# A two-layer diffusion backbone with experts: the combine spread over four engines, a norm in pairs of tiles, overflow rows turned earlier, loads held

**Profile.** How to read it: one execution, slowest core, us unless ns; L and a number is a source line. 1 busy time by engine, 2 the same in 40 slices (tenths; PEclk the granted TensorE clock), 3 DMA queues, 4 the chain that set the end, 5 groups by cost and what they waited for, 6 DMA issues and landing times.

```text
span 1819.8 us, 23831 instructions
## 1 busy us (share of the span) xinstructions
PE 1526.8 (84%) x9857; PEld 893.6 (49%) x9857; DVE 634.0 (35%) x1308; ACT 297.8 (16%) x649; POOL 176.2 (10%) x170
## 2 busy tenths in 40 slices
PE   3999888899999985999999629886889984988782
PEld 1445558744444343666665325553864434544441
DVE  1444674853203162010100064477474124111013
ACT  1243211144010000000000022520023000000001
POOL 1004200122000000000000020220012000000000
PEclk8999998999999986999999859998899996999886
DMA  9651215111316777999999441231313376999994
GB/s 337 261 216 43 87 35 186 48 46 44 102 34 209 303 321 289 380 388 390 389 386 345 157 161 47 77 99 35 105 47 114 94 267 260 383 385 397 393 397 148
DMA packets 117665, 382.39 MB, mean 210 GB/s; under 512 B 37838, under 2 KB 42086, under 8 KB 102710
## 3 DMA queue, kind: packets, MB, share of 16 engines
q1 hardware_dynamic: 101318, 343.92, 50.9%
q0 software_dynamic: 7440, 24.88, 4.3%
q10 hardware_dynamic: 8800, 12.07, 1.8%
HBM read 355.59 MB, written 25.23 MB: 209 GB/s over the span
## 4 chain that ended last, share of the span: by engine, by line
PE 65%; DMA 13%; DVE 11%; SPq 6%; ACT 2%; issue 2%; ACTq 0%; POOL 0%; DVEq 0%; POOLq 0%
PE bank L1299 10%; PE bank L1200 9%; PE bank L995 6%; PE bank L908 6%; PE bank L1129 5%; PE bank L1223 5%; PE bank L1308 5%; DMA RING<-in_w_up 4%; PE bank L847 4%; PE bank L1320 3%; SPq L540 2%; SPq L602 2%; DMA RING<-in_w_down 2%; PE bank L932 2%; DMA HT<-in_w_up 2%
## 5 line engine op out<-in xcount | busy, mean ns | idle before, releaser
L1299 PE MATMUL bank<-RING,WORK 128*64 128x256 f32 x1760 | 218.7, 406 | 33.5 <-DMA RING<-in_w_up 23.7
L1299 PEld LDWEIGHTS bank<-RING,WORK 128*64 128x64 f32 x1760 | 137.2, 146 | 114.0 <-issue 64.2
L908 PE MATMUL bank<-HT,RING 128*128 128x512 f32 (+1 forms) x384 | 159.8, 571 | 5.0 <-DVE HT L1801 3.3
L2361 DVE TENSOR_TENSOR WORK<-bank,WORK 128x384 f32<-128x384 f32 (+1 forms) x32 | 15.7, 492 | 323.2 <-PE bank L1320 168.6
L908 PEld LDWEIGHTS bank<-HT,RING 128*128 128x128 f32 x384 | 73.4, 195 | 85.5 <-issue 80.1
L847 PE MATMUL bank<-RING,HT 128*128 128x496 f32 (+3 forms) x320 | 112.8, 508 | 2.9 <-DMA RING<-in_w_in 2.9
L1308 PE MATMUL bank<-RING,WORK 128*64 128x512 f32 x432 | 98.7, 598 | 3.8 <-ACT WORK L1661 2.6
L1129 PE MATMUL bank<-RING,HT 128*128 128x512 f32 x192 | 89.9, 612 | 4.4 <-ACT RING L1555 4.4
L847 PEld LDWEIGHTS bank<-RING,HT 128*128 128x128 f32 x320 | 60.6, 191 | 52.6 <-issue 45.0
L1223 PE MATMUL bank<-RING,HT 128*128 128x512 f32 x192 | 84.8, 597 | 1.3 <-DVE HT L2193 1.3
L1200 PE MATMUL bank<-RING,WORK 128*128 128x512 f32 x192 | 83.3, 593 | 1.7 <-DVE WORK L2172 1.7
(11 more groups left out here) (345 smaller groups left out, 1950.6 us busy)
## 6 DMA issues: line engine op xcount, KB each, us to landing
RING<-in_w_gate SPq DMA_DIRECT2D x28, 2048.0 KB, 10.8
RING<-in_w_down SPq DMA_DIRECT2D x27, 2048.0 KB, 12.5
RING<-in_w_up SPq DMA_DIRECT2D x27, 2048.0 KB, 10.8
RING<-in_w_mod SPq DMA_DIRECT2D x24, 2048.0 KB, 9.3
RING<-in_w_in SPq DMA_DIRECT2D x18, 2048.0 KB, 8.7
HT<-in_w_up SPq DMA_DIRECT2D x5, 2048.0 KB, 13.4
HT<-in_w_down SPq DMA_DIRECT2D x5, 2048.0 KB, 11.7
expert_rows<-WORK ACTq DMA_DIRECT2D x68, 128.0 KB, 7.3
```

What stands on the lines that cost most here:

```text
L908: mm = pe.matmul(bank[i % 2][:, n], w[:, k, (c % 4) * P:(c % 4 + 1) * P], HT[:, k, n], start=k == 0, stop=k == KD - 1)
L1299: mm = pe.matmul(bk[64 * q:64 * q + 64, 0:256], xT[:, u, k * c:k * c + 64], w[:, k, 256 * q:256 * q + 256], start=k == 0, stop=k == KD - 1)
```

**Timings so far.**

| quantity | value |
|---|---|
| median of three runs | 1822.89 us (1818.78 to 1823.47) |
| profiled execution | 1821.7 us, span of the trace 1819.8 us |
| TensorE busy | 1526.8 us (84%) |
| VectorE, ScalarE, GpSimd busy | 634.0, 297.8, 176.2 us |
| granted TensorE clock, mean | 0.922 of full speed |
| chain that ended last | TensorE 65%, DMA 13%, VectorE 11% |
| overflow blocks that ran | two in layer 0, none in layer 1 |

**Reference program.**

```python
for l in range(DEPTH):                                   # DEPTH = 2
    h = modulate(rmsnorm(x, norm1_g[l]), sh1, sc1)       # hc likewise for the context
    y, yc = mix_tokens(h, hc, ...)
    x = x + g1 * y
    h = modulate(rmsnorm(x, norm2_g[l]), sh2, sc2)
    x = x + g2 * moe(h, w_router, router_bias, w_gate[l], w_up[l], w_down[l])
    if need_ctx:                                         # layer 0 alone
        xc = xc + cg1 * yc
        xc = xc + cg2 * moe(modulate(rmsnorm(xc, norm2_g[l]), csh2, csc2), ...)
return rmsnorm(x, final_g)

def moe(h, ...):     # combine[t, e]: normalised score of token t's two experts, else 0
    for e in range(N_EXPERTS):
        he = silu(t @ w_gate[e]) * (t @ w_up[e])
        out = out + combine[:, e:e + 1] * (he @ w_down[e])
```

**Change tried.** Five things are done at once. Of the four passes of the combine, ScalarE makes the first (`weigh`), VectorE the second (`joined`), GpSimd the multiply by `g2bc`, and VectorE the last (`added`); for layer 0 these calls stand in front of layer 1's first norm, interleaved with it. That norm's root and refinement are made for tiles 0 and 1, then for 2 and 3. The final squares follow each tile's sum instead of both. The first overflow block's rows are turned within the last expert (always, whatever `nblk` is), and `nblk` is read before the experts. In layer 0 SyncE waits for the first gather before it issues the third matrix of expert 1 and all later loads.

```diff
@@ -268,7 +268,7 @@
 
         per_layer = {
             "b_load": 128, "modmm": NMOD, "modev": 3, "modfold": 2, "modT_mm": 1, "modT_ev": 1, "modstore": 64, "bcload": 80,
-            "rs0": 1, "xn": NT, "xt_mm": NT, "xt_ev": NT, "xt_ea": NT, "pj_mm": CHT, "pj_pad": CHT, "pj_conv": CHT, "pj_silu": CHT,
+            "rs0": 2, "cb_a": NT, "cb_s": NT, "cb_p": NT, "xn": NT, "xt_mm": NT, "xt_ev": NT, "xt_ea": NT, "pj_mm": CHT, "pj_pad": CHT, "pj_conv": CHT, "pj_silu": CHT,
             "l2sq": 8, "l2ln": 8, "l2mm": 8, "l2out": 8, "tr_mm": 8, "tr_ev": 8, "row_mm": 3 * NT, "row_ev": 3 * NT,
             "gpre_d": 1, "gpre_mm": 1, "gpre_x": 1, "gpre_y": 1, "gpre_z": 1, "gpre_e": 1, "gpre_n": 1,
             "p1_gu": 8, "p1_mb": 8, "p1_kk": 4, "p1_grow": 8, "p1_d": 8, "p1_r": 8, "p1_n": 8, "p1_a": NT, "p1_at": NT,
@@ -285,7 +285,7 @@
             "ygl0": 32, "ygl1": 32, "ygl2": 32, "ygl3": 32,
         }
 
-        last = {"row_mm": 8, "kt_mm": 3, "kt_ev": 3, "at_s": 8, "at_tr": 8, "at_o": 4, "mT_mm": 2, "mT_ev": 2,
+        last = {"at_n": 8, "cb_a": 2, "cb_s": 2, "cb_p": 2, "row_mm": 8, "kt_mm": 3, "kt_ev": 3, "at_s": 8, "at_tr": 8, "at_o": 4, "mT_mm": 2, "mT_ev": 2,
                 "mg_mm": 16, "mg_a": 8, "mg_d": 8, "m2_mm": 4, "m2_ev": 4, "y_mm": 4, "y_ev": 4, "h2row": 2, "r_tr": 2, "r_mm": 2,
                 "comb": 2, "ygl2": 0, "ygl3": 0}
         counts = [per_layer, {**per_layer, **last}]
@@ -296,9 +296,10 @@
             "pe_rows": ("row_mm", "lv_w5", "at_tr", "r_tr"), "pe_turn": ("p1_grow", "lv_t5", "at_o", "mT_mm", "r_mm"),
             "pe_level": ("l2mm", "p1_tr", "lv_w6"),
             "dve_front": ("xn", "modT_ev", "xt_ev", "pj_conv", "kt_ev", "mT_ev", "mg_d", "m2_ev", "y_ev", "h2row", "r_hot", "blocks",
-                          "r_sort", "routed", "comb"),
-            "dve_gate": ("gt_ev", "gpre_x", "gpre_d", "gpre_z", "gpre_n", "p1_d", "sub_x", "sub_xt", "lv_m5"),
-            "act_front": ("rs0", "xt_ea", "pj_pad", "o_rs", "mg_a", "n2rs0", "r_a"), "act_gate": ("gpre_y", "gpre_e", "p1_r", "lv_y"),
+                          "r_sort", "routed"),
+            "dve_gate": ("gt_ev", "gpre_x", "gpre_d", "gpre_z", "gpre_n", "p1_d", "sub_x", "sub_xt", "lv_m5", "cb_s"),
+            "pool_end": ("at_n", "cb_p"),
+            "act_front": ("rs0", "xt_ea", "pj_pad", "o_rs", "mg_a", "n2rs0", "r_a", "cb_a"), "act_gate": ("gpre_y", "gpre_e", "p1_r", "lv_y"),
         }
         sem, before = {}, [{n: 0 for n in per_layer}, dict(per_layer)]
         for stage, names in stages.items():
@@ -617,6 +618,7 @@
                     expert_part(0, 2)
                     expert_part(1, 0)
                     expert_part(1, 1)
+                    sp.wait_ge(s["xgl0"], 16)
                 else:
                     for j in range(3):
                         expert_part(1, j)
@@ -769,6 +771,10 @@
                     for c in range(2):
                         pool.indirect_dma_start(yg[:, 2 * j + c, :], None, y_dram,
                                                 bass.IndirectOffsetOnAxis(pos_u[:, c, t:t + 1], 0)).then_inc(s[f"ygl{j}"], 16)
+                pool.wait_ge(s["g2load"], c0["g2load"] + 32)
+                for j, t in enumerate(active(l)):
+                    pool.wait_ge(s["cb_s"], c0["cb_s"] + j + 1)
+                    pool.tensor_tensor(yg[:, 2 * j, :], yg[:, 2 * j, :], g2bc[:, stream(t), :], ALU.mult).then_inc(s["cb_p"], 1)
 
 
         @block.tensor
@@ -1347,6 +1353,14 @@
                                                start=k == 0, stop=k == KF - 1)
                     mm.then_inc(s["ed_mm"], 1)
 
+                def turn(half, u):
+
+                    for k in range(4 * half, 4 * half + 4):
+                        x = xg[0:EXTRA, u, :].rearrange("p (i k) -> p k i", k=KD)[:, k, :]
+                        mm = pe.transpose(bank[half][:, (k % 4) * EXTRA:(k % 4 + 1) * EXTRA], x, ident[0:EXTRA, 0:EXTRA])
+                    mm.then_inc(s[f"xg_mm{half}"], 1)
+
+                nblk = pe.value_load(meta[0:1, MORE:MORE + 1], min_val=0, max_val=MORE)
                 gather_turn(0, 0)
                 gather_turn(0, 1)
                 for e in range(NE):
@@ -1356,24 +1370,18 @@
                     first(e, 1)
                     if e < NE - 1:
                         gather_turn(e + 1, 0)
+                    else:
+                        pe.wait_ge(s["xgl0"], 16 * (NE // 2 + 1))
+                        pe.wait_ge(s["xg_ev0"], NE)
+                        turn(0, 0)
                     turn_hidden(e)
                     if e < NE - 1:
                         gather_turn(e + 1, 1)
+                    else:
+                        pe.wait_ge(s["xg_ev1"], NE)
+                        turn(1, 0)
                     second(e)
 
-                nblk = pe.value_load(meta[0:1, MORE:MORE + 1], min_val=0, max_val=MORE)
-                def turn(half, u):
-
-                    for k in range(4 * half, 4 * half + 4):
-                        x = xg[0:EXTRA, u, :].rearrange("p (i k) -> p k i", k=KD)[:, k, :]
-                        mm = pe.transpose(bank[half][:, (k % 4) * EXTRA:(k % 4 + 1) * EXTRA], x, ident[0:EXTRA, 0:EXTRA])
-                    mm.then_inc(s[f"xg_mm{half}"], 1)
-
-                pe.wait_ge(s["xgl0"], 16 * (NE // 2 + 1))
-                pe.wait_ge(s["xg_ev0"], NE)
-                pe.wait_ge(s["xg_ev1"], NE)
-                turn(0, 0)
-                turn(1, 0)
                 with pe.Fori(0, MORE // 2) as i:
                     for u in range(2):
                         b = i * 2 + u
@@ -1431,12 +1439,19 @@
                 act.preload_act_table_set(LN_EXP)
                 if l == 0:
                     act.wait_ge(x_loaded, 32)
+                if l:
+                    weigh(l - 1, 0)
+                    weigh(l - 1, 1)
                 for t in range(NT):
                     if l:
                         act.wait_ge(S[l - 1]["comb"], before[l - 1]["comb"] + t + 1)
                     link(act.activation(nsq[l], X[:, t, :], ACT.Square, accum_out=ss[:, t:t + 1]))
-                link(act.activation(st1[:, 0:NT], ss[:, 0:NT], ACT.Ln, scale=1.0 / D, bias=con("eps")))
-                act.activation(rstd[:, 0:NT], st1[:, 0:NT], ACT.Exp, scale=-0.5).then_inc(s["rs0"], 1)
+                    if l and t < 2:
+                        weigh(l - 1, t + 2)
+                    if t % 2:
+                        c = slice(t - 1, t + 1)
+                        link(act.activation(st1[:, c], ss[:, c], ACT.Ln, scale=1.0 / D, bias=con("eps")))
+                        act.activation(rstd[:, c], st1[:, c], ACT.Exp, scale=-0.5).then_inc(s["rs0"], 1)
                 act.wait_ge(s["modT_ev"], c0["modT_ev"] + 1)
                 for t in range(NT):
                     act.wait_ge(s["xt_mm"], c0["xt_mm"] + t + 1)
@@ -1585,6 +1600,7 @@
                 act.wait_ge(s["routed"], c0["routed"] + 1)
                 act.wait_ge(y_zeroed, 16)
                 C = CAP[l]
+                nblk = act.value_load(meta[0:1, MORE:MORE + 1], min_val=0, max_val=MORE)
 
                 def gathered(e):
                     act.wait_ge(s["xg_mm1"], e + 1)
@@ -1617,12 +1633,12 @@
                     hidden(l, e)
                     if e < NE - 1:
                         gathered(e + 1)
+                    else:
+                        act.wait_ge(s["xg_mm1"], NE + 1)
+                        act.wait_ge(s["eu_mm"], NE - 1)
+                        act.copy(xT[:, 0, 4 * EXTRA:8 * EXTRA], bank[1][:, 0:4 * EXTRA]).then_inc(s["xg_ev1"], 1)
                     store(e)
 
-                nblk = act.value_load(meta[0:1, MORE:MORE + 1], min_val=0, max_val=MORE)
-                act.wait_ge(s["xg_mm1"], NE + 1)
-                act.wait_ge(s["eu_mm"], NE - 1)
-                act.copy(xT[:, 0, 4 * EXTRA:8 * EXTRA], bank[1][:, 0:4 * EXTRA]).then_inc(s["xg_ev1"], 1)
                 with act.Fori(0, MORE // 2) as i:
                     for u in range(2):
                         b = i * 2 + u
@@ -1643,14 +1659,22 @@
 
                 if l == DEPTH - 1:
                     act.preload_act_table_set(LN_EXP)
-                    act.wait_ge(s["comb"], c0["comb"] + 2)
+                    weigh(l, 0)
+                    weigh(l, 1)
                     for j, t in enumerate(act_t):
+                        act.wait_ge(s["comb"], c0["comb"] + j + 1)
                         link(act.activation(fsq, X[:, t, :], ACT.Square, accum_out=ss[:, j:j + 1]))
                     link(act.activation(st1[:, 0:2], ss[:, 0:2], ACT.Ln, scale=1.0 / D, bias=con("eps")))
                     act.activation(rstd[:, 0:2], st1[:, 0:2], ACT.Exp, scale=-0.5).then_inc(once["f_rs"], 1)
                     for j, t in enumerate(act_t):
                         act.wait_ge(once["f_out"], j + 1)
                         act.dma_start(out[0, j * P:(j + 1) * P, :], X[:, t, :]).then_inc(stored, 16)
+
+            def weigh(l, j):
+
+                s, c0 = S[l], before[l]
+                act.wait_ge(s[f"ygl{j}"], c0[f"ygl{j}"] + 32)
```

(76 more changed lines are left out.)

**Effect.** Run time went down by 0.77%.

The changed kernel takes 1808.2 us (median of five, 1805.6 to 1811.22) against 1822.89 us: a ratio of 0.9923 with a 95% interval of 0.9904 to 0.9942. Its profiled span is 1803.7 us, where that of before was 1819.8 us.

What follows compares the result with a forecast made beforehand. The prediction saw a chain of latencies between stages, with TensorE waiting in gathers, combine and norm. Savings of 4, 6, 3.5 and 2 us sum to 15.5, less 1 for contention: 1808.5 us from 1822.89, between 1802 and 1816.

Steps and rivals of the forecast that it cites:

- slower outcome of 1830 us: Whole kernel: GpSimd's multiply takes 4 us or more in both combines and held loads delay expert two; slower 0.03.
- First gather: Layer 0, before the first expert: with two loads held the gather takes about 4.5 us, not 8.5; 4 us saved.
- Overflow turn: Layer 0, before the first overflow block: 5.02 us idle and 1.1 us of turning go; 6 us saved.
- Combine and norm of layer 0: Layer 0's combine to layer 1's modulated evictions: spread passes and norm by pairs start these near 1079 us; 3.5 us saved.
- End of layer 1: Last combine, from landed gather to final squares: 9.2 us before, squares then end about 2 us earlier.
- 1 us for contention: Whole kernel: 1 us taken off the summed saving of 15.5 us.

**Why the prediction was right, and where it was not.**

The forecast was 1808.5 us from 1822.89; measured were 1808.2 us. The total was right, but of its four terms two were too small, one was nearly absent and one had the wrong sign. The slower outcome of 1830 us did not come: GpSimd's multiply stayed at 3.26 us beside VectorE, short of the 4 us named for it, and the second expert did not wait for its weights.

**Main cause.** Two waits of TensorE in layer 0 went away: the one for the first expert's gather (5.3 us between the traces) and the one ahead of the first overflow block (8.2 us). With the held loads and the early turn alone, and the old combine and norm, the kernel stood at 0.9929 (0.9906 to 0.9953) of the time before, like the whole change at 0.9923 (0.9904 to 0.9942).

**First gather: 4 us forecast, 5.3 measured.** The step was that the gather of 96 rows is slow because five 2 MB loads are still being served when it is issued. From its issue to its landing it took 9.37 us in the trace before and 4.15 us with the last two loads held (forecast: 8.5 and 4.5). The 5.55 us from which the forecast set out were not those of a gather with little beside it: three more gathers, issued about 1.25 us apart, shared that stretch. With the hold taken out of the changed kernel TensorE idled 10.17 us again and the ratio rose to 0.9962. The Trainium skill, "DMA: Bandwidth & Descriptors", section "Queues, rings and completion order", says that each DMA engine goes round the queues that have work; the slower gather beside the loads agrees. That the held loads cost nothing was right: the 16 experts took 295.71 us instead of 295.47.

**Overflow turn: 6 us forecast, 8.2 measured.** The pause itself was sized rightly: 5.02 us of idle time and 1.1 us of turning. Left out was the clock. After the pause the first overflow block's 64 matmuls had a mean granted clock of 0.77 (between the two levels, 1.2 and 2.4 GHz) and took 9.2 us; without the pause they had 1.00 and took 7.1 us. With the turn put back alone, the 5.02 us pause, a clock of 0.79 and 8.87 us returned. The Trainium skill, "TensorE: Matmul & The Clock Gate", section "What's actually happening", says that an idle array drops to the lower of two clocks and that activity releases it; the rows agree.

**Combine and norm of layer 0: 3.5 us forecast, 0.1 measured. This step failed.** The forecast took GpSimd's multiply at 2.0 us or a little more, the other passes at about 1.2, and all of them as overlapping, with 1 us taken off for contention in the whole kernel. But VectorE and GpSimd stood in each other's way on these tiles. The multiply was 2.33 us alone and 3.26 beside VectorE's sum into `X`, 0.93 us longer, and a two-column operation of the norm became 2.31 us instead of 0.17. From the first weighting to the first modulated eviction the forecast had 23.7 us, and it was 27.3. Of the missing 3.6 us, 2.1 are that one operation, which waited for the last multiply to end; 0.6 us were lost up to it and 0.9 us behind it. Two other traces with the same combine and norm gave 28.1 us (loads not held) and 28.7 us (overflow rows turned late), and one with the old combine behind the other two parts gave 26.8, so the spread combine gained nothing.

A tile came every 4.81 us, where VectorE alone had needed 4.5. In the trace of the changed kernel that pace is a ring: a tile's sum, its square on ScalarE, the weighting of the tile two later, the join (VectorE's weighted add of the second row) and the next sum. My first explanation, that this order of ScalarE costs the gain, was tested by weighing all four tiles first: a tile then came every 4.43 us and the stretch was 0.8 us shorter, not 2.7. The blocking was the next limit there, as a join of 1.28 us became 3.38 beside the multiply; besides, the tiles' rows, gathered in turn, landed 4.1, 8.3 and 10.6 us after those of the first. With the multiply back on VectorE the joins and the small operation had their short times again, and the first transposes came 2.0 us sooner (18.5 us after the first weighting instead of 20.5), although VectorE then had more to do. The Trainium skill, "SBUF — State Buffer", section "Who interferes with whom", says that a VectorE instruction with two inputs in SBUF contends with a GpSimd instruction that reads SBUF, not with one that only writes it; that `tensor_scalar` can enter a mode with two ports, which contends with GpSimd; and that in this mode the engine that issues second blocks fully. The rows agree with each: the multiply was stretched beside the two-input sum; the two-column scalar operation ended when the multiply did, and beside GpSimd's memset, which reads nothing, such an operation was stretched to 0.91 us while a two-input one stayed at 0.16.

**End of layer 1: 2 us forecast, 1.4 us lost.** The forecast had the squares end 9.5 us after the first tile's rows had landed; it was 11.9 us, 0.4 us later than before. Of the 2.4 us too much, 1.5 are the join (1.89 us for 1.28) and the multiply (3.26 for 2.33). The rest, by an estimate from these rows, comes from the second tile: its weighting waited for its rows and began 3.0 us after the first tile's, where before they had landed by the time VectorE was done with the first. So the blocking is not the only cause: with the multiply back on VectorE and no such stretching it was 12.2 us, with the second weighting 3.75 us after the first. Another 1.0 us lies behind the issue of the outputs: 5.3 us from there to the end instead of 4.3. In the seven traces it is 5.3 us in the four kernels with GpSimd's multiply and 4.3 to 4.4 in the three without it, so it comes with that multiply; the traces do not show how.

**The sum.** Forecast were 15.5 us less 1 us for contention; the changed stretches of the two traces give 5.3 + 8.2 + 0.1 - 1.4 = 12.2 us, and the medians differ by 14.7 us. The profiled spans differ by 16.1 us, and the remaining 3.9 us lie mostly in unchanged code, the mixer of layer 1 above all. In the traces of the seven kernels that mixer, from its first projection to the slot table, took 435.6 to 440.8 us; in two like stretches of 30 us within it the granted clock was 0.89 before and 1.00 after. It took 440.8 and 439.3 us with the old combine and 435.6 to 438.8 with the new one; whether the shifted start of the mixer does something to the clock stays open. So the close match of total and forecast was partly luck. The two terms that were too small made up for 3.5 of the 6.8 us that the two combines fell short, the 1 us for contention for another 1, and unchanged code ran 3.9 us shorter in these traces.

**What to carry to other kernels.**

Look for the places where the engine that bounds the kernel stands alone for some microseconds, and ask what ends that wait: here a small gather behind loads of which the held ones were first used 36 us after it had landed, and a turn that could be done inside the expert before. Count what the engine loses after the wait as well, from rows of the same operation behind a pause and without one. Before moving a pass from VectorE to GpSimd, look for rows of both at work at the same time on operands of the same kind: if the durations stretch, add up what they stretch by instead of overlapping them. Ask also when each tile's rows arrive, as no spreading of passes makes them come sooner.

**What the runs showed of the hardware.**

- VectorE and GpSimd blocked each other for most of an instruction: a multiply on GpSimd of 2.33 us took 3.26 beside one sum of 1.22 us on VectorE, and operations on VectorE of 0.17 and 1.28 us took 2.31 and 3.38 beside the multiply.
- A pause of 5.02 us cost TensorE another 1.8 to 2.1 us in the next 64 matmuls (8.87 and 9.2 us instead of 7.1).
- A gather of 96 rows took 9.37 us with five 2 MB loads issued ahead of it (9.00 us with the hold taken out of the changed kernel) and 4.15 us with three.
- The rows that the combine of layer 0 needs landed tile by tile: with all four tiles weighed first, ScalarE waited for the rows each time, and the fourth weighting began 10.6 us after the first (1054.06 against 1043.45 us).
- With a multiply on GpSimd in the last stage, the span ended 5.3 us after the outputs were issued, and 4.3 to 4.4 us without one.
